# V stage of the up-projection from raw float32 weights, and squares added on VectorE ahead of one sum over partitions

## Chip, cores and metric

One Trainium2 chip, all 8 cores. Each core computes 256 of the 2048 tokens and all 1024 channels; there is no traffic between cores. The metric is device microseconds of the slowest core, median of several runs.

## What is computed

One decoder layer of a hybrid trunk: a short gated convolution as token mixer, then a gated convolutional FFN, both behind RMSNorm and modulated by shift, scale and gate from a conditioning vector. Everything is float32; D is 1024 and D_FF is 2816.

```python
mod = silu(c) @ ada_w + ada_b                 # 6 x 1024: sh1, sc1, gt1, sh2, sc2, gt2
h = rmsnorm(x, g1) * (1 + sc1) + sh1
b_gate, c_gate, xh = split(h @ sc_in, 3)
y = (b_gate * causal_dwconv(c_gate * xh, sc_conv)) @ sc_out      # 3 taps
x = x + gt1 * y
h = rmsnorm(x, g2) * (1 + sc2) + sh2
u, g = split(h @ ffn_up, 2)
x = x + gt2 * ((silu(causal_dwconv(u, ffn_conv)) * g) @ ffn_down)
```

## The kernel before

Channels lie on the 128 partitions, tokens (256 and up to 4 of halo) on the free dimension. Weights come in 98 units of 8 tiles of 128x128, in the order in which they are multiplied: 24 units for the input projection (`U_IN`), 8 for the out-projection (`U_OUT`, units 24 to 31), 44 for the up-projection (`U_UP`, from unit 32), 22 for the down-projection. SP alone issues every load, in program order, into a ring of seven raw slots (`RAW`), with 48 blocks of `ada_w` of the same size, 512 KB, mixed in (ring of eight).

To keep float32 precision, a unit is split: ScalarE (ACT) copies it to `w_hi` in the fp32r type, VectorE (DVE) makes `w_lo` as the difference (`split` on both engines). The activations are split the same way, and `product` issues three matmuls, hi·hi, hi·lo and lo·hi. Units in `RAW_UNITS` are not split: `raw_product` issues one matmul on float32 data, whose rows in the trace come in two records. A raw slot is free for its next load when `w_lo` is made (split units) or when TensorE (PE) has used it (raw units); `w_used` counts this, and the first matmul of unit n+1 says that unit n is done.

The order is written out by hand in steps: at step s, PE works on unit s, and ACT and DVE run what is listed for s, each in program order. Out-projection, for each output tile d: PE multiplies (`out_products`), and after d = 3, 4, ... adds up squares of an earlier tile over the partitions with three small matmuls (`sum_chunk`, into banks 4 to 6); DVE makes the new x (`add_mixer`, L695); ACT squares it (`square`, L412) and makes `v_hi`, the x times the norm's scale (`make_v_hi`, L493); DVE makes `v_lo` (`make_v_lo`, L701). In each of these steps DVE also splits one unit (L663) and multiplies one `ada` block with the condition (`add_up`, L601).

The v stage follows: the first six output tiles of the up-projection (`V_OUTS`) are multiplied with v, which is not yet divided by the norm's root, so that they can start before the root is known; `rescale` multiplies the results with it later. Units 32 to 35 hold output tiles 0 to 3, two input chunks each, units 36 and 37 tiles 4 and 5. The shift enters as two more columns of v (`make_v_shift_hi` on ACT, `make_v_shift_lo` on DVE, L707). Meanwhile the root is made: `take_mean` (DVE), a power on GpSimd, `spread_rstd` (PE, L906), `copy_rstd` (ACT). From it DVE and ACT make the normal h in hi and lo for the units from 38 on (`scale_h` L646, `make_h_hi` L466 and L467, `make_h_lo` L656), between splits of units 38 to 41. Unit 38 is the first that uses it, chunk by chunk.

`mixer_out_bank(d)` is d modulo 4: output tile d of the out-projection takes the bank of tile d-4 when DVE has read that.

## Time and profile before

| | |
|---|---|
| median of 3 runs | 322.13 us (321.55 to 324.46) |
| the profiled execution | 321.8 us |
| its span, first to last instruction of the slowest core (core 1) | 320.3 us; cores 317.5 to 320.3 us |
| PE busy | 302.3 us (94%) |
| DVE busy | 242.7 us (76%) |
| ACT busy | 166.6 us (52%) |
| DMA | 79.20 MB, mean 247 GB/s |

All times below are microseconds from the start of core 1's span. The profiled execution has 1.5 us outside the span. Matmuls overlap in the records: one starts every 0.12 us although its row shows 0.28 us, so their cost is read from one start to the next; the same holds, more weakly, for DVE and ACT.

### The profile page before, as it was taken

The page shows a single profiled execution, that of the slowest core. Times are in us where ns is not written, and L with a number is a line of the kernel's source. Part 1 is how long each engine was busy: PE and PEld are TensorE (multiplying, and loading weights), DVE is VectorE, ACT ScalarE, POOL GpSimd, SP SyncE. Part 2 cuts the span into 40 slices and gives each one's busy share as a digit, 9 for nine tenths or more (in the row PEclk, how much of TensorE's full clock was granted, in tenths as well). Part 3 has the DMA queues.
Part 4 walks back from the last instruction along what each step waited for, and adds up shares of the span by engine and source line. Part 5 has one row for each costly group of instructions (what it writes and reads, how often), then busy time and mean ns, then how long its engine had stood idle before and what let it go on. Part 6 is the DMA issues. An engine that isn't in the chain of part 4 may idle for free.

```text
span 320.3 us, 7024 instructions; the slowest of 8 cores (317.5 to 320.3 us)
## 1 busy us (share of the span) xinstructions
PE 302.3 (94%) x2440; PEld 294.3 (92%) x2440; DVE 242.7 (76%) x410; ACT 166.6 (52%) x296; POOL 3.9 (1%) x10
## 2 busy tenths in 40 slices
PE   6877679999999899989999999999999999999996
PEld 3866678999999899989999999999999999999996
DVE  0789984799989799999789999977887774445510
ACT  3446545544454577777486866546465563333300
POOL 1200000000000000100000000000000000000000
PEclk9999999999999999999999999999999999999999
DMA  6999999999999999975638677776486667755000
GB/s 179 305 324 336 337 343 311 328 328 337 339 337 299 341 331 342 332 256 163 216 113 295 232 270 244 278 257 237 167 293 190 192 202 230 225 183 132 31 23 17
DMA packets 22645, 79.20 MB, mean 247 GB/s; under 512 B 2513, under 2 KB 3665, under 8 KB 22610
## 3 DMA queue, kind: packets, MB, share of 16 engines
q1 hardware_dynamic: 22610, 78.75, 74.9%
q8 instruction: 20, 0.33, 0.5%
q14 instruction: 15, 0.12, 0.1%
HBM read 77.69 MB, written 1.05 MB: 246 GB/s over the span
## 4 chain that ended last, share of the span: by engine, by line
PE 68%; DMA 12%; DVE 9%; issue 6%; ACT 3%; SPq 1%; DVEq 0%; ACTq 0%
PE ps L867 21%; PE ps L871 20%; PE ps L870 20%; DMA ada<-ada_t 9%; PE ps L879 7%; DVE ada L601 4%; DMA cols_sb<-cols 3%; DVE w_lo L663 2%; DVE h_lo L656 1%; DVE x L695 1%; DVE h L646 1%; ACT w_hi L419 1%; DVE mid_lo L701 1%; ACT halo_shift L442 0%; ACT mid_hi L493 0%
## 5 line engine op out<-in xcount | busy, mean ns | idle before, releaser
L867 PE MATMUL ps<-h_hi,w_hi 128*128 128x258 f32 (+2 forms) x448 | 127.1, 284 | 8.7 <-DVE h_lo L637 8.3
L870 PE MATMUL ps<-h_lo,w_hi 128*128 128x258 f32 (+2 forms) x448 | 125.8, 281 | 0.0
L871 PE MATMUL ps<-h_hi,w_lo 128*128 128x258 f32 (+2 forms) x448 | 125.6, 280 | 0.0
L419 ACT ACTIVATE w_hi<-raw 128x1024 fp32r<-128x1024 f32 x92 | 96.4, 1051 | 36.1 <-PE ps L867 25.3
L663 DVE TENSOR_TENSOR w_lo<-raw,w_hi 128x1024 fp32r<-128x1024 f32 x92 | 111.1, 1218 | 3.0 <-ACT w_hi L419 2.6
L867 PEld LDWEIGHTS ps<-h_hi,w_hi 128*128 128x128 f32 x448 | 84.2, 188 | 10.2 <-issue 10.2
L871 PEld LDWEIGHTS ps<-h_hi,w_lo 128*128 128x128 f32 x448 | 84.5, 189 | 0.0
L870 PEld LDWEIGHTS ps<-h_lo,w_hi 128*128 128x128 f32 x448 | 84.1, 188 | 0.1
L867 PE MATMUL ps<-mid_hi,w_hi 128*128 128x256 f32 (+2 forms) x288 | 81.1, 281 | 1.9 <-DVE mid_lo L688 1.0
L870 PE MATMUL ps<-mid_lo,w_hi 128*128 128x256 f32 (+2 forms) x288 | 80.2, 278 | 0.0
L871 PE MATMUL ps<-mid_hi,w_lo 128*128 128x256 f32 (+2 forms) x288 | 80.2, 278 | 0.0
L601 DVE SCALAR_TENSOR_TENSOR ada<-ada,cond 128x1024 f32<-128x1024 f32 x48 | 57.8, 1217 | 0.6 <-DMA ada<-ada_t 0.6
L867 PEld LDWEIGHTS ps<-mid_hi,w_hi 128*128 128x128 f32 x288 | 54.1, 188 | 2.3 <-issue 2.3
L871 PEld LDWEIGHTS ps<-mid_hi,w_lo 128*128 128x128 f32 x288 | 54.1, 188 | 0.0
L870 PEld LDWEIGHTS ps<-mid_lo,w_hi 128*128 128x128 f32 x288 | 54.1, 188 | 0.0
L754 DVE SCALAR_TENSOR_TENSOR work<-ps,gate,x 128x256 f32<-128x256 f32 x8 | 3.9, 483 | 33.9 <-PE ps L871 33.9
L513 ACT ACTIVATE work<-ps,cols_sb 128x256 f32<-128x256 f32 x19 | 8.9, 469 | 24.9 <-PE ps L871 24.9
L728 DVE SCALAR_TENSOR_TENSOR work<-ps,cols_sb,work 128x256 f32<-128x256 f32 x19 | 9.1, 481 | 10.2 <-ACT work L513 10.2
L434 ACT ACTIVATE scale<-mod_sum,scale_bias,cols_sb 128x1 f32<-128x1 f32 x16 | 6.1, 383 | 16.4 <-DVE ada L601 16.4
L517 ACT ACTIVATE work<-work 128x256 f32<-128x256 f32 x22 | 9.2, 419 | 9.3 <-DVE work L731 9.0
L879 PE MATMUL ps<-more_h,raw 128*128 128x260 f32 (+1 forms) x48 | 11.4, 384 | 0.3 <-ACT more_h L451 0.3
L488 ACT ACTIVATE mid_hi<-work 128x258 fp32r<-128x258 f32 x8 | 3.2, 415 | 15.4 <-DVE work L684 15.4
(82 smaller groups left out, 213.3 us busy)
## 6 DMA issues: line engine op xcount, KB each, us to landing
raw<-weights SPq DMA_DIRECT2D x98, 512.0 KB, 6.1
ada<-ada_t SPq DMA_DIRECT2D x48, 512.0 KB, 15.4
x<-x_t SPq DMA_DIRECT2D x2, 520.0 KB, 5.1
out_t<-work SPq DMA_DIRECT2D x8, 128.0 KB, 3.5
cols_sb<-cols SPq DMA_DIRECT2D x1, 77.5 KB, 9.2
work<-c_row SPq DMA_DIRECT2D x1, 4.0 KB
```

What stands on the lines that cost most here:

```text
L419: act.activation(w_hi[:, n % SPLIT, :], raw[:, n % RAW, :], ACT.Copy).then_inc(w_hi_made, 1)
L434: act.activation(scale[:, stage, k:k + 1], mod_sum[:, v:v + 1], ACT.Identity, scale=cols[:, gain:gain + 1], bias=scale_bias[:, stage, k:k ...
L513: act.activation(z(f), u[:, HALO:N2], ACT.Copy, scale=cols[:, tap:tap + 1]).then_inc(u_tapped, 1)
L517: act.activation(z(f), z(f), ACT.Silu).then_inc(silu_made, 1)
L601: dve.scalar_tensor_tensor(out=block_of, in0=block_of, scalar=1.0, in1=cond[:], op0=ALU.mult, op1=ALU.mult, accum_out=mod_sum[:, v * NK + ...
L663: dve.tensor_tensor(w_lo[:, n % SPLIT, :], raw[:, n % RAW, :], w_hi[:, n % SPLIT, :].bitcast(F32), ALU.subtract).then_inc(w_lo_made, 1)
L728: dve.scalar_tensor_tensor(out=z(f), in0=u[:, 1:1 + OWN], scalar=tap(1), in1=z(f), op0=ALU.mult, op1=ALU.add).then_inc(u_tap1, 1)
L754: dve.scalar_tensor_tensor(out=result(d), in0=ps[:, down_bank(d), 0:OWN], scalar=gate[:, 1, d:d + 1], in1=x[:, d, 2 * HALO:N1], op0=ALU.mu ...
L867: first = pe.matmul(out_cols, hi, v_hi, start=start, stop=False)
L870: pe.matmul(out_cols, hi, v_lo, start=False, stop=False)
L871: op = pe.matmul(out_cols, lo, v_hi, start=False, stop=stop)
L879: return pe.matmul(ps[:, o % BANKS, 0:cut.stop - cut.start], raw[:, n % RAW, tile * P:(tile + 1) * P], h_in(k)[:, cut], start=k == 0, stop ...
```

## The change

`RAW_UNITS` takes in units 32 to 37, so that nothing splits them, and v is one float32 tensor (`v_rows`, in the memory of the convolution's work tiles), so that each of the 48 products of the v stage is one float32 matmul instead of three. `make_v_lo` and `make_v_shift_lo` go. The squares of the eight x tiles are added on DVE into one tile (`add_squares`), and PE sums that one over the partitions once, behind the first unit of the v stage. Each output tile of the out-projection has its own bank, `mixer_out_bank(d)` is d. `rescale` waits for the whole v stage, as its outputs lie where v lay.

```diff
-RAW_UNITS = (NK - 2, NK - 1, NK, NK + 1, 20, 22)
+RAW_UNITS = (NK - 2, NK - 1, NK, NK + 1, 20, 22) + tuple(range(U_UP, U_UP + V_OUTS))
...
+            return sq[:, 0 if d == 0 else 1 + (d - 1) % (SQ_RING - 1), 0:N2]
...
-            return d % SUMS
+            return d
...
                 act.wait_ge(x1_made, d + 1)
                 if d >= SQ_RING:
-                    act.wait_ge(summed, 1 + d - SQ_RING + 1)
-                act.activation(sq[:, d % SQ_RING, 0:N2], x[:, d, HALO:N1], ACT.Square).then_inc(squared, 1)
+                    act.wait_ge(squares_summed, d - SQ_RING + 1)
+                act.activation(sq_of(d), x[:, d, HALO:N1], ACT.Square).then_inc(squared, 1)
...
-                act.activation(v_hi[:, d, V_SHIFTS:V_N], x[:, d, HALO:N1], ACT.Copy, scale=scale[:, 1, d:d + 1]).then_inc(v_hi_made, 1)
+                act.activation(v_rows[:, d, V_SHIFTS:V_N], x[:, d, HALO:N1], ACT.Copy, scale=scale[:, 1, d:d + 1]).then_inc(v_ready, 1)
...
+            def add_squares(d):
+
+                dve.wait_ge(squared, d + 1)
+                if d > 1:
+                    dve.wait_ge(squares_summed, d - 1)
+                dve.tensor_tensor(sq[:, 0, 0:N2], sq[:, 0, 0:N2], sq_of(d), ALU.add).then_inc(squares_summed, 1)
...
-                dve.wait_ge(chunk_done, up_chunk(g))
+                dve.wait_ge(chunk_done, up_chunk(V_OUTS - 1))
...
-                for i in range(V_UNITS):
-                    if v_shift_step(i) == s - 1:
-                        make_v_shift_lo(i)
...
-                for j in blocks:
+                for j in blocks[:1]:
                     add_up(j)
-                for d in range(NK):
+                for d in range(1, NK):
                     if mixer_out_step(d) == s:
-                        make_v_lo(d)
+                        add_squares(d)
+                for j in blocks[1:]:
+                    add_up(j)
...
-                product(n, tile, ps[:, o, 0:V_N], v_hi[:, k, :], v_lo[:, k, :], k == 0, k == NK - 1, tile == 0)
+                op = pe.matmul(ps[:, o, 0:V_N], raw[:, n % RAW, tile * P:(tile + 1) * P], v_rows[:, k, :],
+                               start=k == 0, stop=k == NK - 1)
+                if tile == 0:
+                    op.then_inc(w_used, 1)
+                elif k == NK - 1:
+                    op.then_inc(chunk_done, 1)
...
-                    if d == OPEN:
-                        for i in range(OPEN - 2):
-                            sum_chunk(i)
-                    sum_chunk(d - 2)
...
-                take_unit(n)
+                pe.wait_ge(raw_loaded[n % RAW], 16 * (n // RAW + 1))
                 pe.wait_ge(v_ready, chunks[-1] + 1)
                 pe.wait_ge(v_shift_ready, i + 1)
                 for o in range(V_GROUP):
                     if i == 0:
-                        pe.wait_ge(x1_made, NK - SUMS + o + 1)
+                        pe.wait_ge(x1_made, o + 1)
                     for k in chunks:
                         v_product(n, o, k, o * V_CHUNKS + k % V_CHUNKS)
-                    if i == 0 and o == 0:
-                        sum_chunk(NK - 2)
-                    if i == 0 and o == 2:
-                        sum_chunk(NK - 1)
-                    if i == 1 and o == 2:
+                    if i == 0 and o == V_GROUP - 1:
+                        pe.wait_ge(squares_summed, NK - 1)
+                        sum_squares(1)
+                    if i == 1 and o == V_GROUP - 1:
                         spread_rstd(1)
```

How it moves instructions. DVE, before, from the out-projection's last tile (L695, new x of tile 7) to the first h (L646); L663 are splits, L601 the ada blocks, L701 `v_lo`:

```order
L695 SCALAR_TENSOR_TENSOR x<-ps,gate,x 128x258 [waits chunk_done,gate_made]
L663 TENSOR_TENSOR w_lo<-raw,w_hi 128x1024 [waits w_hi_made]
L601 SCALAR_TENSOR_TENSOR ada,mod_sum<-ada,cond 128x1024 [waits ada_loaded5]
L701 SCALAR_TENSOR_TENSOR mid_lo<-x,scale,mid_hi 128x258 [waits v_hi_made]
L626 TENSOR_SCALAR mean_sq<-ps 86x3 [waits summed]
L707 TENSOR_TENSOR mid_lo<-shift,mid_hi 128x2x2 [waits v_shift_hi_made]
L663 TENSOR_TENSOR w_lo<-raw,w_hi 128x1024 [waits w_hi_made]
L601 SCALAR_TENSOR_TENSOR ada,mod_sum<-ada,cond 128x1024 [waits ada_loaded6]
L663 TENSOR_TENSOR w_lo<-raw,w_hi 128x1024 [waits w_hi_made]
L601 SCALAR_TENSOR_TENSOR ada,mod_sum<-ada,cond 128x1024 [waits ada_loaded7]
L646 SCALAR_TENSOR_TENSOR h<-x,scale,rstd 128x258 [waits scale_made,rstd_copied]
```

The same stretch of DVE with the change (L704 is the new x, L603 an ada block, L629 `add_squares`, L635 the mean, L655 the first two h):

```order
L704 SCALAR_TENSOR_TENSOR x<-ps,gate,x 128x258 [waits chunk_done,gate_made]
L603 SCALAR_TENSOR_TENSOR ada,mod_sum<-ada,cond 128x1024 [waits ada_loaded5]
L629 TENSOR_TENSOR sq<-sq 128x258 [waits squared,squares_summed]
L635 TENSOR_SCALAR mean_sq<-ps 86x3 [waits summed]
L603 SCALAR_TENSOR_TENSOR ada,mod_sum<-ada,cond 128x1024 [waits ada_loaded6]
L603 SCALAR_TENSOR_TENSOR ada,mod_sum<-ada,cond 128x1024 [waits ada_loaded7]
L655 SCALAR_TENSOR_TENSOR h<-x,scale,rstd 128x258 [waits scale_made,rstd_copied] x2
```

The splits are gone, the last square is added behind the ada block of buffer 5, and the mean now stands ahead of the blocks of buffers 6 and 7.

PE at the start of the v stage with the change (L911 are v products, L890 the sum of squares, L899 the spread of the root; before, three matmuls stood for each product, and a sum behind every tile of the out-projection from the fourth on):

```order
L911 MATMUL ps<-work,raw 128x260 [waits raw_loaded4,v_ready,v_shift_ready,x1_made]
L911 MATMUL ps<-work,raw 128x260
...
L890 MATMUL ps<-ones,sq 86x1 [waits squares_summed]
L890 MATMUL ps<-ones,sq 86x1 x2
L911 MATMUL ps<-work,raw 128x260 [waits raw_loaded5,v_ready,v_shift_ready]
L911 MATMUL ps<-work,raw 128x260 x7
L899 MATMUL ps<-ident,rstd_col 128x86 [waits rstd_made]
L899 MATMUL ps<-ident,rstd_col 128x86 x2
L911 MATMUL ps<-work,raw 128x260 [waits raw_loaded6,v_ready,v_shift_ready]
```

The single sum stands between the first and the second unit of the stage, with four more units behind the spread.

SP's queue, the loads of units 37 to 47 up to an ada block, before:

```order
L359 DMA raw<-weights 128x1024 [waits w_lo_made] x11
L364 DMA ada<-ada_t 128x1024 [waits ada_done]
L359 DMA raw<-weights 128x1024 [waits w_lo_made] x4
L364 DMA ada<-ada_t 128x1024 [waits ada_done]
L359 DMA raw<-weights 128x1024 [waits w_lo_made] x4
```

and with the change:

```order
L361 DMA raw<-weights 128x1024 [waits w_lo_made] x2
L361 DMA raw<-weights 128x1024 [waits w_used] x6
L361 DMA raw<-weights 128x1024 [waits w_lo_made] x3
L366 DMA ada<-ada_t 128x1024 [waits ada_done]
L361 DMA raw<-weights 128x1024 [waits w_lo_made] x4
```

Nothing changes its place, but the six loads of units 39 to 44 now wait for PE instead of DVE.

## Rows read from the trace of the kernel before

**Rows 1.** Windows: us, busy us (count) of each engine, clock, DMA share, GB/s
```profile
113.00:136.50 23.50, 22.83 (x204) 22.41 (x203) 22.32 (x42) 17.36 (x39) 0.85 (x1) 1.00 1.00 334
136.50:153.50 17.00, 15.66 (x127) 15.12 (x126) 15.97 (x35) 12.49 (x28) 0.00 (x0) 1.00 0.64 206
153.50:170.00 16.50, 16.50 (x144) 16.50 (x143) 13.06 (x33) 11.03 (x21) 0.00 (x0) 1.00 0.49 175
```

**Rows 2.** PE timeline (start us, us, instruction), out-projection with sums of squares
```profile
113.70 0.28 PE L871 MATMUL ps<-mid_hi,w_lo 128*128 128x258 f32 x1
114.12 1.30 PE L893 MATMUL ps<-ones,sq 128*86 128x1 f32 x12
115.29 0.36 PE L867 MATMUL ps<-mid_hi,w_hi 128*128 128x258 f32 x1
...
118.25 0.55 PE L893 MATMUL ps<-ones,sq 128*86 128x1 f32 x6
118.66 0.36 PE L867 MATMUL ps<-mid_hi,w_hi 128*128 128x258 f32 x1
```

**Rows 3.** PE timeline, v stage and the unit behind it
```profile
128.76 0.37 PE L867 MATMUL ps<-mid_hi,w_hi 128*128 128x260 f32 x1
...
135.49 0.80 PE L906 MATMUL ps<-ident,rstd_col 86*128 86x86 f32 x6
136.08 0.37 PE L867 MATMUL ps<-mid_hi,w_hi 128*128 128x260 f32 x1
...
149.59 0.28 PE L867 MATMUL ps<-h_hi,w_hi 128*128 128x258 f32 x1
...
153.34 0.28 PE L867 MATMUL ps<-h_hi,w_hi 128*128 128x256 f32 x1
```

**Rows 4.** PE timeline, output tile 22, multiplied with raw weights
```profile
94.67 1.48 PE L879 MATMUL ps<-h,raw 128*128 128x260 f32 x6
...
97.99 0.47 PE L867 MATMUL ps<-h_hi,w_hi 128*128 128x258 f32 x1
98.30 0.28 PE L870 MATMUL ps<-h_lo,w_hi 128*128 128x258 f32 x1
```

**Rows 5.** DVE timeline, one step of the out-projection; first and last h
```profile
117.65 0.48 DVE L695 SCALAR_TENSOR_TENSOR x<-ps,gate,x 128x258 f32<-128x258 f32 x1
118.04 1.22 DVE L663 TENSOR_TENSOR w_lo<-raw,w_hi 128x1024 fp32r<-128x1024 f32 x1
119.18 1.22 DVE L601 SCALAR_TENSOR_TENSOR ada<-ada,cond 128x1024 f32<-128x1024 f32 x1
...
120.32 0.48 DVE L701 SCALAR_TENSOR_TENSOR mid_lo<-x,scale,mid_hi 128x258 fp32r<-128x258 f32 x1
120.72 0.48 DVE L695 SCALAR_TENSOR_TENSOR x<-ps,gate,x 128x258 f32<-128x258 f32 x1
...
139.41 0.48 DVE L646 SCALAR_TENSOR_TENSOR h<-x,scale,rstd 128x258 f32<-128x258 f32 x1
...
152.28 0.48 DVE L656 SCALAR_TENSOR_TENSOR h_lo<-h,shift,h_hi 128x256 fp32r<-128x256 f32 x1
```

**Rows 6.** ACT timeline, a split and the h behind it
```profile
140.39 1.06 ACT L419 ACTIVATE w_hi<-raw 128x1024 fp32r<-128x1024 f32 x1
141.36 0.28 ACT L466 ACTIVATE h_hi<-h,halo_shift 128x2 fp32r<-128x2 f32 x1
```

**Rows 7.** Tile ada, SP's issues from 109 to 116 us
```profile
L364 SPq DMA_DIRECT2D ada<-ada_t x3: 486/780/1005, 109.8 to 115.9; - x3
DMA to landing us min/median/max: 18.4/18.5/18.9
```

**Rows 8.** Tile raw, SP's issue of 122.9 us
```profile
L359 SPq DMA_DIRECT2D raw<-weights x1: 328/328/328, 122.9 to 122.9; - x1
DMA to landing us min/median/max: 15.0/15.0/15.0
```

**Rows 9.** Tile raw, SP's five issues from 147.4 to 163.5 us
```profile
DMA to landing us min/median/max: 3.1/3.8/4.8
```

More of the change, by code:

```diff
@@ L235, in build_program @@
         V_N = V_SHIFTS + N2
-        V_AT = H_ROW - V_N
-        v_cols = slice(NK * H_ROW, 2 * NK * H_ROW)
-        v_hi = mid_hi[:].rearrange("p f n -> p (f n)")[:, v_cols].rearrange("p (k n) -> p k n", n=H_ROW)[:, :, V_AT:H_ROW]
-        v_lo = mid_lo[:].rearrange("p f n -> p (f n)")[:, v_cols].rearrange("p (k n) -> p k n", n=H_ROW)[:, :, V_AT:H_ROW]
+        assert V_N == ROW
+        v_rows = work[:, 0:NK * ROW].rearrange("p (k n) -> p k n", n=ROW)
         c_row = work[0:1, NK // 2 * PAIR:NK // 2 * PAIR + D]
@@ L337, in v_shift @@
             columns = shift[:, 1, ks].rearrange("p (k n) -> p k n", n=1).broadcast_to([P, V_CHUNKS, V_SHIFTS])
-            return columns, v_hi[:, ks, 0:V_SHIFTS], v_lo[:, ks, 0:V_SHIFTS]
+            return columns, v_rows[:, ks, 0:V_SHIFTS]
         def groups_of(stage):
@@ L456, in make_first_h_hi, with make_v_shift @@
                 act.activation(h_hi[:, k, :], h_in(k), ACT.Copy).then_inc(h_hi_made, 1)
-            def make_v_shift_hi(i):
-                columns, hi, _ = v_shift(i)
+            def make_v_shift(i):
+                columns, out_of = v_shift(i)
                 act.wait_ge(shift_made, NK + V_CHUNKS * (i + 1))
-                act.activation(hi, columns, ACT.Copy).then_inc(v_shift_hi_made, 1)
+                act.activation(out_of, columns, ACT.Copy).then_inc(v_shift_ready, 1)
             def make_h_hi(k):
@@ L696, in add_mixer @@
                                          op0=ALU.mult, op1=ALU.add).then_inc(x1_made, 1)
-            def make_v_lo(d):
-                dve.wait_ge(v_hi_made, d + 1)
-                dve.scalar_tensor_tensor(out=v_lo[:, d, V_SHIFTS:V_N], in0=x[:, d, HALO:N1], scalar=scale[:, 1, d:d + 1],
-                                         in1=v_hi[:, d, V_SHIFTS:V_N].bitcast(F32), op0=ALU.mult, op1=ALU.subtract).then_inc(v_ready, 1)
-            def make_v_shift_lo(i):
-                columns, hi, lo = v_shift(i)
-                dve.wait_ge(v_shift_hi_made, i + 1)
-                dve.tensor_tensor(lo, columns, hi.bitcast(F32), ALU.subtract).then_inc(v_shift_ready, 1)
             def rescale(f):
@@ L887, in first_product, with sum_squares @@
                     op.then_inc(w_used, 1)
-            def sum_squares(stage, slot, first, last):
+            def sum_squares(stage):
                 groups, size = groups_of(stage)
                 for g in range(groups):
-                    op = pe.matmul(ps[0:size, SUMS + g, 0:1], sq[:, slot, g * size:(g + 1) * size], ones[:, 0:1],
-                                   start=first, stop=last)
+                    op = pe.matmul(ps[0:size, SUMS + g, 0:1], sq[:, 0, g * size:(g + 1) * size], ones[:, 0:1],
+                                   start=True, stop=True)
                 op.then_inc(summed, 1)
-            def sum_chunk(d):
-                pe.wait_ge(squared, d + 1)
-                sum_squares(1, d % SQ_RING, d == 0, d == NK - 1)
             def spread_rstd(stage):
```

24 lines of the change are left out of this document (11 added, 13 removed).

## The prediction

> **What bounds the kernel now.** I first cut the span into windows. From 153.5 us on PE is busy without a gap at full granted clock, with DMA at half its share, and the list of PE's waits has none that begins after 153 us; so whatever moves the start of unit 39, at 153.34 us [rows 3], moves the end by as much. Ahead of that, between 113 and 136.5 us, three things are near their limit together: PE 22.83 of 23.5 us, DVE 22.32, and DMA at a share of 1.00 [rows 1]. From 136.5 to 153.5 us DVE is still at 15.97 of 17 us, and DMA has room, 0.64. The change touches nothing that runs before 113 us. So the whole question is at what time unit 39 starts, and three chains compete for it: PE's own work, the data that PE waits for from DVE and ACT, and loads that arrive in the order of SP's queue.
>
> Then the timelines. PE in the out-projection: products, a block of sums, products [rows 2]. DVE: each step is new x, split, ada block, `v_lo`, from 117.65 to 120.72 us, 3.07 us [rows 5], and PE's step is 3.37 us (115.29 to 118.66 [rows 2]). Last, tile by tile, the time from issue to landing of the loads.
>
> **PE's own work.** The tile d = 3 ends at 113.70 + 0.12 = 113.82 us, and the next starts at 115.29: the first two sums cost 1.47 us. A tile of 24 matmuls takes 118.25 - 115.29 = 2.96 us, of which 0.08 is the slow start behind a sum, so 2.88; the step is 3.37, so each later sum costs 0.49 [rows 2]. Without them the v stage starts at 113.82 + 4 x 2.88 = 125.34 us instead of 128.76 [rows 3], 3.42 us earlier. It can start then: unit 32 asks for v of tiles 0 and 1 alone, made in step 26, and for raw weights. Units 30 and 31 need DVE's splits; that of unit 31 ends at 120.72 + 0.40 + 1.14 = 122.26 us [rows 5] for a start at 122.46. The margin is 0.2 us (0.4 for unit 30), and I price it at nothing; a miss costs its own size (rival 5).
>
> The own bank for each tile frees PE from a wait for x of tile d-4. It never showed as a wait, so it is worth nothing in itself; what it allows is that unit 32 no longer waits for the last x tiles.
>
> Each product of the v stage was three matmuls, 0.36 us. A raw one is in the trace: eight of them, of the same 260 columns, run from 94.67 to 97.99 us, and the next product loses another 98.30 - 97.99 - 0.12 = 0.19 us, so 3.51 us for eight, 0.439 each [rows 4]. 48 products cost 6 x 3.51 = 21.06 us where they cost 17.3; the change pays 3.8 us there. One sum stays, 0.41 us (118.25 to 118.66 [rows 2]), and one spread, 0.59 (135.49 to 136.08 [rows 3]). Both were there before; two sums within the v stage go.
>
> The Trainium skill, FP8 and Floating Point Precision, TensorE Precision Notes, says that true float32 takes four passes through the array. Against three passes of the split form that would be 0.481 us a product, 5.8 us dearer than before in all, and the sum below would come out at no gain. This case's row has 0.439, because each of the three matmuls costs more than its share of columns; the row is used.
>
> **What PE waits for.** The sum needs the last `add_squares`. I take an addition at the 0.40 us of the `v_lo` it replaces (120.32 to 120.72 [rows 5]); a plain addition of two tiles is no dearer, and 0.34 would change nothing here. Step 27 and 28 of DVE keep their 3.07 us: x of step 28 starts at 120.72, step 29 at 123.79. From step 29 on there is no split, 1.14 us less (118.04 to 119.18): step 30 starts at 125.72, step 31 at 127.65, and its ada block could run at 128.05. But that block is the one which SP issued at 109.8 us, with 18.4 us to landing: 128.2 us [rows 7]. Then 1.14 + 0.40: the squares are complete at 129.75, and PE has them at 129.85. PE finished unit 32 at 125.34 + 3.51 = 128.85. So a new stall of 1.0 us.
>
> Then: sum to 130.26, unit 33 to 133.77, spread to 134.36 (mean and power hide behind unit 33: GpSimd's part is 0.85 us [rows 1] and 3.5 are there), four units to 148.4. Unit 38, 2.88 us if h is there, and 0.08 for its slow start: unit 39 at 151.36 instead of 153.34. **The sum is 2.0 us less.**
>
> **Is h there?** Before, PE got the last h at 152.76 (152.28 + 0.48 [rows 5]), 0.9 us late; DVE began h at 139.41. With the change the root is copied at about 135.5 at the latest (the spread shows 0.80 us from its start at 133.77 [rows 3], and ACT's copy of one row is an operation of under half a microsecond). The two ada blocks ahead of h land at 112.8 + 18.9 = 131.7 and 115.9 + 18.5 = 134.4 [rows 7], so DVE is free for h at 135.5, 3.9 us earlier. ACT, however, splits unit 38 ahead of its first part of h, and the load of 38 lands at 122.9 + 15.0 = 137.9 [rows 8]. The split takes 0.97 us (140.39 to 141.36 [rows 6]), so ACT's first h is at 138.9 instead of 141.36, and the last `h_lo` at 152.76 - 2.46 = 150.3. PE asks for it at 148.4 + 7 x 0.36 = 150.9. It fits by 0.6 us; beyond it each microsecond is paid in full. Removed on DVE in this stretch: one split (unit 37) and the waits for ACT's shift, both cover for that.
>
> Behind the `w_used` wait of SP stand the loads of 39 to 44 in order, then 45 to 47 and an ada block. Unit 39 is issued at 130.3, 40 at 134.4, 41 at 137.9, 42 at 141.4. The backlog is gone by then and a load takes 3.1 to 4.8 us [rows 9], so 41 is there by 142.7; ACT comes to split it only behind h of chunk 5, some 4 us ahead of the last h, about 146. Hidden.
>
> After unit 39 the stage is shifted as a whole. `rescale` waited behind the last h and one split and still does; v is finished at 148.4, ahead of it: nothing. ACT's squares wait for additions two tiles back: nothing. Six splits on ACT: ACT has room, nothing.
>
> Against the profiled execution, 321.8 - 2.0 = 319.8 us. The median of the runs, 322.13, lies 0.3 above it, so I say 320.1.
>
> **Rivals.**
> 1. Everything on time: the loads land a microsecond sooner, or DVE finds its block there. Then the stall of 1.0 us goes, and the gain is 3.0 us: 319.1. For it: on PE alone the sum is that. Against: the three landings are 18.4 to 18.9 us in a queue at share 1.00, and nothing ahead of them is changed.
> 2. Raw products cost four thirds of three: 2.0 us more, no gain, 322.1. Against: rows 4. The Trainium skill's page above is the rule that would give this.
> 3. Weight supply behind the stage: loads 44 to 48 now start in a burst at 148.4, after PE's use, where they were spread before. If unit 44 or 45 is split too late for PE, the 2.0 us are given back one for one, down to nothing: about 321.8. For it: up to six loads stand in one queue. Against: PE wants unit 44 at 165 us, 17 us after the issue.
> 4. Slower: the released loads land late. ACT takes its work in order, and if the load of unit 41, issued at 137.9, takes L us, then h is complete at 137.9 + L + 2.7 (split, two parts of h, one `h_lo`). Up to L = 10.3 nothing happens; from 12.3 on the kernel is slower than before; at the 15.0 us that the load of 122.9 took [rows 8] the last h comes at 155.6, 4.7 us late, and the time is 320.1 + 4.7 = 324.8. For it: loads issued until 123 us took that. Against: the queue is shorter by six loads at that time, and rows 9.
> 5. The change doesn't shorten what it says: PE without its sums runs into DVE's splits of units 30 and 31, and the v stage starts later than 125.34. For it: DVE's step of 3.07 us is longer than the 2.88 that PE then needs, and the margins are 0.4 and 0.2 us. Against: from unit 32 on no split is needed, so PE can lose no more than DVE is late by then; if every step of DVE is 0.4 us longer (a wait of an addition for ACT's square), that is some 1 us: 321.1.
>
> **Chances.** Forecast with its own range of 319.3 to 321.0: 0.60. Rival 1 0.17, rival 2 0.04, rival 3 0.06, rival 4 0.07, rival 5 0.06. Unknown costs: the raw product 0.435 to 0.445 each (0.5 us in all), landings 1 us either way, the h chain 0.6 early to 1.5 late. The range of 318.8 to 322.5 takes in rivals 1, 2, 3 and 5 and leaves out 4 and the better half of 1. A measurement of this kernel can tell about 1% from no change, 3.2 us. More than 3.2 us faster needs rival 1 and something besides: 0.14. Slower by more than 3.2 us needs most of rival 4: 0.06. The rest is 0.80.
>
> **What will show it.** Right: in the changed kernel's PE timeline the v stage starts at about 125.3; eight raw products take 3.5 us; the sum of squares stands behind a wait of about 1 us for DVE; the first and the last h come some 3.9 and 2.4 us earlier; PE has no wait after unit 39. DVE's block of step 31 starts when its load lands. Wrong: a wait of PE for `w_lo` in the out-projection (rival 5); waits of ACT for raw loads of 40 or 41, and of PE for h (rival 4); waits of PE for `w_lo` from unit 42 on (rival 3); raw products at 0.48 (rival 2); a prompt sum (rival 1).

## The result and the profile after

The changed kernel takes 326.43 us (median of 12 executions), the kernel before 323.63 us on the same chip (12 executions); the ratio is 1.0092, with a 95% interval of 1.0058 to 1.0127. It is slower by 0.9%, where I forecast 0.6% faster; the time is outside the range of 318.8 to 322.5 us. In some executions several cores run at a visibly lower granted clock; these are left out of every ratio below.

The profiled execution took 325.55 us. The cores, with the mean granted clock of each:

```profile
core 0: 322.6 us, clock 1.000
core 1: 320.3 us, clock 0.995
core 2: 319.3 us, clock 1.000
core 3: 324.0 us, clock 0.995
core 4: 322.4 us, clock 1.000
core 5: 319.0 us, clock 0.999
core 6: 320.8 us, clock 0.995
core 7: 323.3 us, clock 1.000
```

The eight cores run the same program, and three of them (0, 4 and 7), all at clock 1.000, are 3 to 4 us longer than core 2, at the same clock. In the kernel before, the profiled cores lay between 317.5 and 320.3 us. So one core's timeline doesn't explain this result, and I read two.

**Up to unit 39.** The stages of [rows 1], now on core 3, the slowest, in windows (us, busy us and count of PE, PEld, DVE, ACT, POOL, then clock, DMA share, GB/s):

```profile
113.00:136.50 23.50, 21.67 (x143) 19.88 (x142) 17.93 (x34) 12.38 (x35) 1.85 (x1) 0.93 0.97 323
136.50:153.50 17.00, 17.00 (x91) 15.13 (x91) 13.07 (x33) 11.82 (x28) 0.00 (x0) 1.00 0.43 134
153.50:170.00 16.50, 16.50 (x142) 16.50 (x141) 14.24 (x31) 11.83 (x23) 0.00 (x0) 1.00 0.99 318
```

DVE has come down from 22.32 to 17.93 us in the first window, and PE no longer stands still in the second. New are a clock of 0.93 in the first and a DMA share of 0.99 in the third, the burst of six loads. What answers to [rows 3], in PE's timeline of core 3:

```profile
124.55 3.67 PE L911 MATMUL ps<-work,raw 128*128 128x260 f32 x16
130.05 0.59 PE L890 MATMUL ps<-ones,sq 128*86 128x1 f32 x6 [1.83 <-DVE sq L629]
130.51 5.44 PE L911 MATMUL ps<-work,raw 128*128 128x260 f32 x16
135.78 0.46 PE L899 MATMUL ps<-ident,rstd_col 86*128 86x86 f32 x3
...
153.36 0.28 PE L864 MATMUL ps<-h_hi,w_hi 128*128 128x256 f32 x1
```

The v stage starts at 124.55 us. Eight products (16 records) take 3.67, and then PE waits 1.83 us for the summed squares. The second unit of eight takes 5.44. The windows around it say why, first core 3, then core 2, at the columns above:

```profile
131.50:135.00 3.50, 3.50 (x10) 2.79 (x9) 1.47 (x3) 0.57 (x2) 1.41 (x1) 0.53 0.95 327
```

```profile
131.50:135.00 3.50, 3.50 (x19) 3.06 (x18) 1.32 (x3) 0.57 (x2) 0.85 (x1) 1.00 0.93 307
```

On core 3 the granted clock is 0.53 there, almost all of the window at 1.2 GHz, half of full speed, and PE gets 10 records done where core 2 gets 19 done at full clock. The fall lasts 3.4 us and comes 1.7 us behind the end of the wait. Cores 1, 3 and 6 show it, and cores 0, 2, 4, 5 and 7 don't, though 0, 2 and 7 waited as long (2.0, 2.0 and 2.15 us). It costs 5.44 - 3.75 = 1.7 us, as the same unit takes 3.75 us on core 2.

Who makes PE wait is in DVE's timeline of core 3; the first line is the ada block of step 30, and brackets hold the idle time before a line and what ended it:

```profile
124.86 1.23 DVE L603 SCALAR_TENSOR_TENSOR ada<-ada,cond 128x1024 f32<-128x1024 f32 x1
...
128.33 1.23 DVE L603 SCALAR_TENSOR_TENSOR ada<-ada,cond 128x1024 f32<-128x1024 f32 x1 [1.50 <-DMA ada<-ada_t]
129.48 0.08 DVE L603 DVE_READ_ACCUMULATOR ada<-ada,cond 128x1 f32 x1
129.48 0.43 DVE L629 TENSOR_TENSOR sq<-sq 128x258 f32<-128x258 f32 x1
```

This is the mechanism that I had priced: the block lands, at 128.33 us where I had 128.2, the last addition runs behind it, and PE waits.

**From unit 39 on.** PE runs without a gap to the end in both kernels. On core 0 of the changed kernel:

```profile
151.88 0.28 PE L864 MATMUL ps<-h_hi,w_hi 128*128 128x256 f32 x1
...
257.37 0.28 PE L864 MATMUL ps<-mid_hi,w_hi 128*128 128x256 f32 x1
...
319.44 0.28 PE L868 MATMUL ps<-mid_hi,w_lo 128*128 128x256 f32 x1
```

and on core 2:

```profile
152.28 0.28 PE L864 MATMUL ps<-h_hi,w_hi 128*128 128x256 f32 x1
...
256.29 0.28 PE L864 MATMUL ps<-mid_hi,w_hi 128*128 128x256 f32 x1
...
316.02 0.28 PE L868 MATMUL ps<-mid_hi,w_lo 128*128 128x256 f32 x1
```

Core 0 starts unit 39 0.4 us ahead of core 2 and does its last matmul 3.42 us behind it. The up-projection takes 105.49 us against 104.01, the down-projection 62.07 against 59.73: together 3.8 us. No wait, no lower clock and no other instruction lies between the two. The counts in one window of 50 us show the same. Core 0, then core 2, clock 1.00 in both:

```profile
260.00:310.00 50.00, 50.00 (x427) 50.00 (x426) 23.10 (x25) 16.98 (x16) 0.00 (x0) 1.00 0.50 145
```

```profile
260.00:310.00 50.00, 50.00 (x443) 50.00 (x442) 22.60 (x24) 16.39 (x16) 0.00 (x0) 1.00 0.43 142
```

PE gets 427 matmuls of 256 columns done, or 443: one each 117.8 ns or 113.3 ns by their starts, in the down-projection. In the up-projection, where units of 258 and of 256 columns take turns, those of 256 come each 117.7 or 114.1 ns and those of 258 each 119.9 or 120.4. I call these the slow pace and the fast pace. In this execution cores 0, 3, 4 and 7 have the slow one from unit 39 to the end, and the other four the fast one. In the profiled execution of the kernel before all eight had the fast one from unit 41 on, core 0 for example:

```profile
260.00:310.00 50.00, 50.00 (x444) 50.00 (x443) 22.19 (x24) 15.98 (x16) 0.00 (x0) 1.00 0.45 142
```

So the difference of the two profiled executions comes out in full. Slowest core after 324.0 us, before 320.3, or 3.7. Unit 39 starts at 153.36 us on the one and 153.34 on the other [rows 3]: nothing. From unit 39 to the last matmul: 105.48 + 62.07 against 104.01 + 59.73, or 3.8 us. The forecast 2.0 us ahead of unit 39 are missing on this core, and 3.8 us behind it are new. Nor are the 2.0 us on the other cores: over all eight, unit 39 starts at 152.65 us on average (151.7 to 153.9), where it started at 151.8 (150.6 to 153.3), 0.9 us later.

### The profile page after: what moved, and what is told of

It reads as the page before. It is cut to its first block, busy times and chain, and to the rows that moved or that the text cites. A ratio compares the mean times of both kernels' runs of the same rounds, so it can differ in the third digit from the quotient of the medians.

```text
span 324.0 us, 6803 instructions; the slowest of 8 cores (319.0 to 324.0 us)
## 1 busy us (share of the span) xinstructions
PE 307.7 (95%) x2350; PEld 297.0 (92%) x2350; DVE 235.2 (73%) x399; ACT 160.8 (50%) x290; POOL 4.9 (2%) x10
## 4 chain that ended last, share of the span: by engine, by line
PE 61%; DMA 14%; DVE 11%; ACT 6%; issue 5%; SPq 1%; DVEq 0%; ACTq 0%
PE ps L864 18%; PE ps L867 18%; PE ps L868 17%; DMA ada<-ada_t 11%; PE ps L911 6%; DVE ada L603 5%; DMA cols_sb<-cols 3%; DVE w_lo L672 3%; ACT w_hi L421 3%; PE ps L876 2%; ACT h_hi L458 1%; DVE work L689 1%; DVE work L686 1%; ACT sq L453 1%; ACT h L453 1%
## 5 line engine op out<-in xcount | busy, mean ns | idle before, releaser
L421 ACT ACTIVATE w_hi<-raw 128x1024 fp32r<-128x1024 f32 x86 | 90.1, 1051 | 35.0 <-PE ps L864 27.3
L672 DVE TENSOR_TENSOR w_lo<-raw,w_hi 128x1024 fp32r<-128x1024 f32 x86 | 103.8, 1218 | 2.6 <-ACT w_hi L421 2.2
L864 PE MATMUL ps<-mid_hi,w_hi 128*128 128x256 f32 (+1 forms) x240 | 67.7, 282 | 0.0
L867 PE MATMUL ps<-mid_lo,w_hi 128*128 128x256 f32 (+1 forms) x240 | 67.5, 281 | 0.0
L868 PE MATMUL ps<-mid_hi,w_lo 128*128 128x256 f32 (+1 forms) x240 | 67.5, 281 | 0.0
L603 DVE SCALAR_TENSOR_TENSOR ada<-ada,cond 128x1024 f32<-128x1024 f32 x48 | 57.9, 1219 | 3.8 <-DMA ada<-ada_t 3.7
L864 PEld LDWEIGHTS ps<-mid_hi,w_hi 128*128 128x128 f32 x240 | 45.8, 191 | 0.0
L868 PEld LDWEIGHTS ps<-mid_hi,w_lo 128*128 128x128 f32 x240 | 45.2, 188 | 0.0
L867 PEld LDWEIGHTS ps<-mid_lo,w_hi 128*128 128x128 f32 x240 | 45.1, 188 | 0.0
L911 PE MATMUL ps<-work,raw 128*128 128x260 f32 x96 | 23.3, 405 | 0.0
L911 PEld LDWEIGHTS ps<-work,raw 128*128 128x128 f32 x96 | 19.2, 202 | 3.2
```

Of the source, the lines that this page charges most:

```text
L421: act.activation(w_hi[:, n % SPLIT, :], raw[:, n % RAW, :], ACT.Copy).then_inc(w_hi_made, 1)
L603: dve.scalar_tensor_tensor(out=block_of, in0=block_of, scalar=1.0, in1=cond[:], op0=ALU.mult, op1=ALU.mult, accum_out=mod_sum[:, v * NK + ...
L672: dve.tensor_tensor(w_lo[:, n % SPLIT, :], raw[:, n % RAW, :], w_hi[:, n % SPLIT, :].bitcast(F32), ALU.subtract).then_inc(w_lo_made, 1)
L864: first = pe.matmul(out_cols, hi, v_hi, start=start, stop=False)
L867: pe.matmul(out_cols, hi, v_lo, start=False, stop=False)
L868: op = pe.matmul(out_cols, lo, v_hi, start=False, stop=stop)
```

## The experiments

The theory after the result (P, for pace; it is theory A of most expectations below): the fast or the slow pace is set, core by core and execution by execution, about where PE's stream enters the up-projection, and the change makes the slow one common, because PE no longer waits for h in unit 38 of all cores. Rivals: the cause of the lost time is the stall and the fall of the clock behind it; raw products or their values slow what follows; or the pace is chance with the same odds in every kernel.

**First group.** These four ran on a chip that grants less clock: the unchanged kernel took 341.05 us there, at a mean clock of 0.91 per core.

`e1_before` is the kernel before, without an edit.

> The kernel before, unchanged, to see how the spans of single cores spread over its executions. In the changed kernel's profile four of eight cores (0, 3, 4, 7) issue matmuls of 256 columns every 0.1177 us from unit 39 to the end, the other four every 0.1133 us as all eight cores did before; over the 1056 such matmuls that is 3.8 to 4.7 us of a core's span. Theory A (the change sets this pace off): here all cores stay at 0.1133, spans 317 to 320.5 us, ratio 1.000. Theory B (it comes by chance, with or without the change): here too some cores have spans above 321.5 us, in most executions, and the profile shows 0.1177 in some cores.

Measured 341.1 us, ratio 0.9995 (0.9979 to 1.0011), as no change should give.

`e2_squares_first`:

```diff
-                for j in blocks[:1]:
-                    add_up(j)
                 for d in range(1, NK):
                     if mixer_out_step(d) == s:
                         add_squares(d)
-                for j in blocks[1:]:
+                for j in blocks:
                     add_up(j)
```

> The change, but each add_squares stands ahead of the ada block of its step on VectorE. In the changed kernel PE waits 1.8 to 2.1 us for the last addition, which stands behind an ada block whose load lands late (0.99 and 1.03 us of waits for it on core 2), and three cores (1, 3, 6) fall to 1.2 GHz for 3.4 us right behind that wait, which costs them 1.5 us more. Theory A: the wait falls to 0 to 1.0 us, no core falls to 1.2 GHz at 131 us, and unit 39 starts 1 to 2 us sooner on all cores (150.5 to 151.5 us); the slow pace of 256-column matmuls stays in some cores, so the time is 1 to 2 us under the changed kernel's, 324.5 to 325.5, ratio to before 1.003 to 1.006. Theory C (the slow pace comes from the wait or the clock's fall): with the wait gone all cores run at 0.1133 us and the time is 319 to 321, ratio 0.99.

Measured 346.19 us, ratio 1.0141 (1.0119 to 1.0163). No core waits for the squares, as expected, and none falls to 1.2 GHz there; but that is not shown to be the edit's doing, as `e3_wait_h`, without this edit, has no such wait on this chip either. The time answers to neither theory, since the changed kernel was not measured here.

`e3_wait_h`, PE waits for the whole of h ahead of unit 38:

```diff
             pe.wait_ge(rstd_copied, 2)
+            pe.wait_ge(h_ready, 2 * NK)
             for o in range(V_OUTS, UP_OUTS):
```

> The change, but PE waits for all eight chunks of h ahead of unit 38, so that it stands still for about 1 us (0.5 to 1.3) between the last raw product and the first split one. Before, PE had two gaps inside unit 38 (0.17 and 0.55 us); the changed kernel has none from the spread to the end. Theory A (PE keeps the pace with which it enters unit 39, and a gap ahead of it gives the fast one): all cores at 0.1133 us, spans 317 to 321.5, time 322 to 324 with the clock's fall on some cores, ratio 0.995 to 1.000, although a wait of 1 us is added. Theory D (the raw products or chance set the pace): four cores or so stay at 0.1177, and the time is 1 us above the changed kernel's, 327, ratio 1.012.

Measured 347.42 us, ratio 1.0160 (1.0128 to 1.0192). Here PE was so late at unit 38 that h was complete, and the added wait took no time; the run tells nothing of the pace.

`e4_sums_only`, the kernel before with the sums and banks of the change, and v still split:

```diff
-            return d % SUMS
+            return d
...
-                    if d == OPEN:
-                        for i in range(OPEN - 2):
-                            sum_chunk(i)
-                    sum_chunk(d - 2)
...
+                    if i == 0 and o == V_GROUP - 1:
+                        pe.wait_ge(squares_summed, NK - 1)
+                        sum_squares(1)
```

> Only the second half of the change: squares added on VectorE, one sum, one bank per output tile; v stays split in hi and lo and units 32 to 37 are split. VectorE has 7 additions more than before and no splits less, so by the step times it makes the last square 1.5 to 2.5 us later against PE, which is 3.4 us earlier: PE waits 3 to 4 us at the sum, and h comes at the time of before or 1 to 2 us later. Theory A (a gap at unit 38 gives the fast pace): PE waits for h in unit 38, so all cores are at 0.1133 and the time is that of before or up to 2 us more, ratio 1.000 to 1.008. Theory D by the raw products: the same. Theory B: slow cores appear here as in before.

Measured 344.89 us, ratio 1.0099 (1.0076 to 1.0122). PE waits for the squares as long as expected, 2.7 to 3.6 us, and on six of eight cores (0 to 5) the granted clock falls to 1.2 GHz for 3.4 or 6.8 us, late in the wait or within 1.7 us of its end. Core 2, its wait, and a window behind it:

```profile
139.20 0.59 PE L907 MATMUL ps<-ones,sq 128*86 128x1 f32 x6 [3.19 <-DVE sq L632]
```

```profile
139.90:143.30 3.40, 3.40 (x18) 3.40 (x18) 3.40 (x6) 1.53 (x4) 1.85 (x1) 0.51 0.82 278
```

But on this chip the clock is lower in other stretches too. The stretch from 125 to 150 us on core 0 of the kernel before, of `e2_squares_first` and of `e4_sums_only` (columns as above, the clock is the third from the end):

```profile
125.00:150.00 25.00, 25.00 (x220) 25.00 (x220) 23.24 (x44) 18.07 (x43) 0.85 (x1) 1.00 0.92 293
```

```profile
125.00:150.00 25.00, 25.00 (x145) 22.86 (x144) 16.62 (x35) 12.15 (x37) 1.75 (x1) 0.88 0.69 233
```

```profile
125.00:150.00 25.00, 21.42 (x160) 21.23 (x159) 23.38 (x45) 16.96 (x39) 1.85 (x1) 0.83 0.86 282
```

Full clock for the first, 0.88 and 0.83 for the others. All three edits lose 1.0 to 1.6% there, whatever they do to the waits; that the clock is the reason is argued from these windows, not shown. One point carries over: in `e4_sums_only`, with no raw product in the v stage, cores 0 to 3 had full clock from unit 39 to 177 us and the slow pace in it (117.7 to 117.8 ns, read by starts), and core 5 had it from 168 us. In the kernel before, on the same chip (`e1_before`), no core had it throughout the first stretch behind unit 39 (113.9 to 115.3 ns). Raw products aren't needed for it. Later in these executions the pace changes with the granted clock: the stretches at full clock on core 0 of `e4_sums_only` have 117.8, 113.5, 117.7, 114.2, 113.7, 117.8 and 113.3 ns.

**Second group.** These ran on a chip whose clock stayed full on most cores; the kernel before took 321.96 us there (29 executions, 320.67 at the least).

`f1_after` is the changed kernel again.

> The changed kernel, unchanged, again, so that the three others of this group have its cores on the same chip beside them. Theory A (the pace of the 256-column matmuls of the up and down projections, 113.3 or 117.8 ns, is set where TensorE's stream enters units 39 to 41; in the kernel before, two short waits of 0.17 and 0.55 us in unit 38 set the fast pace on all eight cores, and the change takes them away): some cores at 117.8 ns from unit 39 to the end, others at 113 to 114, slowest core some 3 us above the kernel before, ratio about 1.009. Theory B (which pace a core gets is chance, whatever the kernel): the kernel before must then show slow cores as often as this one, and the ratio comes from the v stage alone (unit 39 starts 0.9 us later): 1.003.

It has no ratio, since in each of its 8 executions some cores had a mean clock of 0.91. Of the profiled one cores 0 to 5 can be read: 0, 2 and 4 had the slow pace, 1, 3 and 5 the fast one. All six had waited for the squares, and the length of the wait doesn't sort them: 0.77, 1.40 and 0.48 us on the slow ones, 1.36, 0.95 and 0.61 on the fast.

`f2_gap`, which brings back a wait where the kernel before had one:

```diff
                     if o == V_OUTS:
                         pe.wait_ge(h_ready, NK + k + 1)
+                        if k == NK - 1:
+                            pe.wait_ge(rescaled, 1)
```

> The changed kernel with a wait added on TensorE in unit 38, ahead of its last product, for VectorE's first rescale: it makes a gap of about 1 us where the kernel before waits for h. It can only delay TensorE at that place. Theory A: all eight cores at 113 to 114 ns from unit 41 on; the gap costs up to 1 us and the pace gives back 3.8 us on the slowest core: 1.0 to 3.5 us faster than the changed kernel alone, ratio to before 0.998 to 1.006. Theory B or a pace set earlier by the raw products: slow cores stay, and it is 0 to 1 us slower than the changed kernel, ratio 1.009 to 1.013.

Compared were two executions of 13, 322.25 and 324.88 us; ratio 1.0012 (0.9926 to 1.0098), which is too wide to tell. The wait, in PE's timeline of core 0, ahead of the last product of unit 38:

```profile
150.46 0.28 PE L868 MATMUL ps<-h_hi,w_lo 128*128 128x258 f32 x1
151.71 0.36 PE L864 MATMUL ps<-h_hi,w_hi 128*128 128x258 f32 x1 [0.97 <-DVE work L716]
```

Seven cores have it, and all seven have the fast pace. Core 7 had a fall of the clock in the v stage, came to unit 38 late, did not wait there, and is the only one with the slow pace. Its window, the first here, answers to that of core 0 behind it:

```profile
260.00:310.00 50.00, 50.00 (x427) 50.00 (x426) 23.83 (x26) 17.40 (x17) 0.00 (x0) 1.00 0.47 153
```

```profile
260.00:310.00 50.00, 50.00 (x444) 50.00 (x443) 22.45 (x24) 16.24 (x16) 0.00 (x0) 1.00 0.49 142
```

`e5_raw_only`, the raw v stage, with sums on PE tile by tile and four banks as before:

```diff
-            return d
+            return d % SUMS
...
+                    sum_chunk(d - 2)
...
-                        pe.wait_ge(squares_summed, NK - 1)
-                        sum_squares(1)
```

> The v stage from raw weights alone: the sums of squares stay on TensorE tile by tile and the out-projection's outputs share four banks, as before. The stage starts where it started before (3.4 us of sums stay), its 48 products take 21.3 us where they took 17.3, so unit 38 starts about 4 us later than before and the waits for h in it are gone. Theory A: unit 39 starts about 3 us later than before and, without the gaps, slow-pace cores appear (3.8 us more on them): ratio 1.015 to 1.022. Theory B: 3 us alone, 1.009. If the 1.2 GHz stretches of 3.4 us on three cores come from TensorE's 2 us wait for the summed squares, none shows here.

Measured 322.84 us, ratio 0.9974 (0.9934 to 1.0014): no change, where both theories had it slower by 0.9% or more. Unit 38 has no wait, as expected, and a typical core ends 1.1 us later than before (320.15 against 319.0, in the table below), but all cores have the fast pace; that makes up for it, since the kernel before has slow cores in some executions. Theory P, in the form that a wait in unit 38 is what makes the pace fast, falls with this run. What this kernel has instead is no wait of PE on any core from 115 us on (three cores stop for 0.12 to 0.14 us at 113 to 114 us, for ACT's squares), and no core shows the 1.2 GHz fall in the v stage either. It also lacks the half of the change that `e4_sums_only` has, which is the other thing that sets the two apart.

`f3_sum_later`, the changed kernel with the sum and the spread half a unit later:

```diff
-                    if i == 0 and o == V_GROUP - 1:
+                    if i == 1 and o == 1:
                         pe.wait_ge(squares_summed, NK - 1)
                         sum_squares(1)
-                    if i == 1 and o == V_GROUP - 1:
+                    if i == 2 and o == 1:
                         spread_rstd(1)
```

> The changed kernel with the product that sums the squares moved behind output 1 of the second v unit (half a unit, 1.9 us later) and the spread of rstd half a unit later too. VectorE's late last addition then has 1.9 us more. The wait of 1.8 to 2.1 us on TensorE shrinks to under 0.4 us, the 3.4 us at 1.2 GHz on three cores go with it (1.7 us there), unit 38 starts 1.5 to 2 us earlier (3.5 on those three cores) and h, which depends on the sum, now comes late for it: a wait in unit 38 of up to 1 us is back. Theory A: with that wait back all cores have the fast pace; unit 39 starts at about 151, time 318.5 to 321 beside 321.8 to 323.6 before, ratio 0.990 to 0.999. If the wait in unit 38 doesn't come back: slow pace on some cores, ratio 1.000 to 1.006.

Seven executions were compared, 319.29 to 323.79 us; ratio 0.9955 (0.9895 to 1.0015). On core 0 the stall is gone:

```profile
124.54 5.42 PE L911 MATMUL ps<-work,raw 128*128 128x260 f32 x24
129.80 0.55 PE L890 MATMUL ps<-ones,sq 128*86 128x1 f32 x6
130.21 1.56 PE L911 MATMUL ps<-work,raw 128*128 128x260 f32 x6
```

On core 2 it isn't, and core 2 is the one with the slow pace:

```profile
124.96 5.42 PE L911 MATMUL ps<-work,raw 128*128 128x260 f32 x24
131.19 0.59 PE L890 MATMUL ps<-ones,sq 128*86 128x1 f32 x6 [0.81 <-DVE sq L629]
```

Cores 1, 3 and 7 have 0.46 to 0.54 us between two matmuls of the v stage at 136 us, where 0.22 is usual, and kept the fast pace; and unit 38 waits for h on core 3 alone, 0.41 us from start to start where 0.12 is usual.

The executions were then counted, not only the profiled ones. Every execution lists each core's span, and for cores at a mean clock of 0.998 or more the spans of a kernel fall into two groups some 4 us apart. On this chip:

| kernel | cores counted | in the longer group | median of the shorter, us | of the longer |
|---|---|---|---|---|
| before | 200 | 14 (7%) | 319.0 | 322.7 |
| `f1_after` | 29 | 16 (55%) | 317.8 | 321.65 |
| `f2_gap` | 43 | 2 (5%) | 318.7 | 322.45 |
| `e5_raw_only` | 76 | 0 | 320.15 | - |
| `f3_sum_later` | 82 | 15 (18%) | 317.0 | 321.2 |

One core of the kernel before, at 321.1 us, lies between its groups and is counted with the shorter. The table leaves out cores with a short fall of the clock. In `f2_gap` these were 18 more (mean 0.992 to 0.998), and 6 of them ended above 323 us. Core 7 of its profile is one, late at unit 38; core 1 is another, but its fall was at 22 us, and it had the wait and the fast pace, so the mean clock doesn't tell where a fall was. Counted with them, at least 8 of 61 cores of `f2_gap` were in the longer group, and at least 20 of 36 of `f1_after`. In the comparison that gave the result, on its own chip, it is 33 of 58 cores (57%) for the changed kernel. So "chance with the same odds in every kernel" is wrong: 14 of 200 against 16 of 29 and 0 of 76. And part of the forecast gain is there on this chip: a typical core of the shorter group ends 1.2 us earlier than before, 317.8 against 319.0. On the chip of the result it is 318.3 (25 cores) against 318.7 (the seven such cores of the profiled execution before). The kernel's time is that of the longest of eight cores, though. With 7% in the longer group about half of all executions have none (0.93 to the eighth is 0.56; of the 27 executions of the kernel before at full clock 15 were below 322 us and the other 12 between 323.3 and 325.5). With 55% practically none is without (0.45 to the eighth is 0.002).

**Third group.** It was to take the last forms apart, and ran on a third chip, again with a lower granted clock, where the kernel before took 339.6 us. There are no ratios from it.

`g3_raw_wait`, the raw v stage alone with a wait added in it:

```diff
+                    if i == 1 and o == 1:
+                        pe.wait_ge(ada_done, 5 * NK)
```

> Raw v stage alone (which had the fast pace of 113.3 ns on each of its 76 core runs at full clock, though unit 38 has no wait in it), with one wait added: TensorE waits in the second v unit, behind its second output, for VectorE's last ada block, some 1.6 us. Theory W (a wait in the v stage, ended by work that waits for a transfer, leaves the pace of the products from unit 39 on to chance): 30 to 70% of cores are 3.8 us longer than the others, ratio to the raw v stage alone 1.015 (1.6 us of wait and 3.8 of pace), some 327.5 us where before has 321.6. Theory S (it is the sum in one product with the outputs in eight banks, not the wait): all cores fast, 1.6 us more than the raw stage alone: ratio about 1.005 to it, 324 us. If the clock falls behind such a wait, some cores show 1.2 GHz for 3.4 us after 135 us, 1.7 us more on them.

Measured 346.51 us: PE was behind DVE in that stretch, the added wait took no time on any core, and theories W and S stay untested.

`g1_first_later`, the edits of `e2_squares_first` and `f3_sum_later` together:

> The changed kernel with the sum's product half a unit later and the additions of squares ahead of the ada block in VectorE's order, so that TensorE has no wait in the first two v units at all. Both theories: no wait for squares, no stretch at 1.2 GHz behind it. A wait of up to 0.5 us at the fourth v unit for the last shift column, which hangs on the last ada block's transfer, stays on some cores. Theory W: slow cores become rarer than the 15 of 82 with the sum later alone, but those with that wait (about half) can still have them: 5 to 15%; fast cores end at 316 to 317.5, runs without a slow core at 319 to 320, ratio 0.985 to 0.995. Theory S: as many slow cores as in the changed kernel, 16 of 29.

Measured 342.79 us. No core waits from 113 us to the end, as expected, but nor does any in `g4_later_gap`, which leaves the additions where they were.

`g4_later_gap`, the edits of `f3_sum_later` and `f2_gap` together:

> The changed kernel with the sum's product and the spread half a unit later, and with the wait of some 1.2 us for VectorE's first rescale ahead of the last product of unit 38. If a wait there, ended by a chain that began with TensorE's own products, sets the fast pace again: no slow cores at all; unit 39 starts at 150.8 to 151.6; all cores 317.5 to 318.7, time 320.0 to 321.0 in every run, ratio 0.990 to 0.996. If the pace stays chance behind it: 10 to 20% slow cores as with the sum later alone.

Measured 342.62 us; the wait in unit 38 didn't arise, since PE came late.

`g5_sums_only`, the kernel of `e4_sums_only`:

> The squares added by VectorE, one sum on TensorE and a bank for each output; the v stage from splits as before. TensorE's v stage starts 2.4 us earlier than before (half of the cores) and waits 1 to 2 us for the summed squares; unit 38 starts 1 to 2 us earlier than before, and h, tied to the sum, comes about as early, so that the wait for h in unit 38 stays on some cores and goes on others. Theory W: slow pace on 20 to 50% of cores, ratio 1.000 to 1.010. If neither wait in the v stage nor the pace appears: 2 us faster, 0.993.

Measured 343.13 us. PE waits for the squares on all eight cores, 2.7 to 3.5 us, and late in each wait or just behind it the granted clock falls to 1.2 GHz for 3.4 or 6.8 us. In its stretch of 125 to 150 us core 0 was at 0.77 of full clock and at 0.89 from 150 to 175 us:

```profile
125.00:150.00 25.00, 22.32 (x157) 22.14 (x156) 22.28 (x41) 16.57 (x37) 1.85 (x1) 0.77 0.78 266
150.00:175.00 25.00, 25.00 (x198) 25.00 (x197) 21.29 (x53) 17.02 (x36) 0.00 (x0) 0.89 0.51 166
```

On this chip the pace changes more than once within one execution, at changes of the clock, so spans say nothing of it. The first stretch behind unit 39 can be read, though: on the six cores of `g5_sums_only` that have full clock from there (2 to 7) it is 117.7 ns. With `e4_sums_only` that makes ten such cores with the single sum and without raw products, all ten slow, against none of eight in the kernel before on the first chip. So the half of the change with the single sum is the likely one, though each of the ten also had a wait of 3.0 to 3.6 us and a fall to 1.2 GHz ahead of it. What else the group adds: on a chip that grants less, all these variants are 3 to 7 us above the kernel before.

## Why the prediction was wrong

- **"Whatever moves the start of unit 39 moves the end by as much."** This is the step that failed. I took the 164 us behind unit 39 as a constant, since PE is busy there without a gap at full clock. It is one of two lengths, 163.7 or 167.6 us (104.0 + 59.7, 105.5 + 62.1). A PE that is busy at full clock has no room for waits, but it isn't thereby at one pace. I had one core's profile; the other seven would not have shown it either, since all eight were fast.
- **"The sum is 2.0 us less."** This failed too, ahead of unit 39. All eight cores wait for the summed squares, so what counts is when PE gets them, and what follows. On core 3 they come at 130.05 us where I had 129.85, the fall of the clock behind them costs 1.7 us, and 0.1 more is spread over the rest: unit 39 at 153.36 instead of 151.36, the whole 2.0. Over the eight cores the squares come at 130.4 us on average. And 153.34, from which I took off 2.0, was core 1, the latest of the eight before; their average was 151.8, only 0.4 us behind my 151.36.
- **The stall of 1.0 us.** The mechanism is as forecast, a block's landing that DVE waits for, with the last addition and PE behind it. The size is wrong: 1.8 to 2.15 us on six cores, 0.85 on two. On core 3 PE had finished unit 32 at 128.2 us where I had 128.85, and got the squares 0.2 us later than I had.
- **Nothing behind the stall.** Missed: I put no cost behind it, and on three of eight cores the clock falls to 1.2 GHz for 3.4 us, 1.7 us more.
- **The v stage starts 3.42 us earlier.** Too much for the average core: it starts at 125.1 us (124.55 to 126.0) where it was 127.45, 2.4 us earlier. Half of the missing microsecond was never there to gain. On six of the eight cores before, the sums cost 2.8 us; on core 1, which I read, they cost 3.4, as PE there stopped for ACT's squares at 114 us. The other half is that the out-projection, ahead of which nothing was changed, started 0.5 us later in this execution. It cost nothing in the end, since every core then waited. PE shows no wait for splits there, so rival 5 didn't come. The first two sums on core 2 of the kernel before take 0.87 us to the next product, where [rows 2] has 1.17:

```profile
113.20 1.01 PE L893 MATMUL ps<-ones,sq 128*86 128x1 f32 x12
114.07 0.36 PE L867 MATMUL ps<-mid_hi,w_hi 128*128 128x258 f32 x1
```

- **Raw products at 0.439 us.** Right: by their starts they take 0.438 us, and the last four units of the stage 13.87 us where I had 14.04. Rival 2 is out; the Trainium skill's rule of four passes (FP8 and Floating Point Precision, TensorE Precision Notes), set against the 0.36 us of the split form's three, would have given an estimated 0.481.
- **h fits by 0.6 us.** Right: no core waits in unit 38; on core 2 the last `h_lo` starts at 149.74 us.
- **Rival 4, released loads late, and rival 3.** Neither came: PE has no wait behind the squares on any core. The result is on the slower side for another reason than the one that I had there.
- **The time before.** The median that I aimed from, 322.13, was of three executions; 12 gave 323.63, all but one between 321.55 and 326.59.

What is shown, and what stays open. Shown: the two paces, their price of 3.8 us a core, the odds in five kernels, and that raw products alone don't make the slow one common (none of 76 cores in `e5_raw_only`) and aren't needed for it (`e4_sums_only`, `g5_sums_only`). Argued, not shown: that of the change it is the half with the single sum (its runs were on chips of lower clock); which part of that half, the wait for the squares, the banks or the additions; that a wait of PE in the v stage makes the pace chance (in `e5_raw_only` no core waits and none is slow; in `f3_sum_later` the slow core is the one that waited longest, but in `f1_after` the length of the wait doesn't sort the cores); and that a wait just ahead of unit 39 mostly brings back the fast one (seven of seven cores in the profile of `f2_gap`, all eight before, though 7% of cores before were slow). The fall of the clock is not what sets the pace: cores 1 and 6 of the changed kernel had it and were fast, 0, 4 and 7 didn't and were slow. The run that would have told more, a wait added to the raw v stage at full clock, did not get its wait. What in PE holds the pace is open too. So is which of the combined versions is best: `f3_sum_later` has the shortest cores of all, 2.0 us below those of the kernel before, and its ratio of 0.9955 still has 1 within its interval.

## What to carry to other kernels

On several cores the time is a maximum, so look at every core's span over many executions before and after a change. Two groups of spans at the same clock mean that odds have changed, and a median of three hides that. Before calling a gapless stretch constant, count instructions in a fixed window on several cores. A stall that was cheap by the sum can be dear by what follows it: here a wait of 2 us was followed by a half clock on three of eight cores and by the slower pace on four. And one core's timeline, the slowest's above all, prices a wait that the others may not have.

## What the runs showed of the hardware

- Matmuls of 256 columns in the split form are issued one each 113.3 or 117.8 ns at full granted clock in the down-projection (114.1 or 117.7 in the up-projection), on different cores of one execution; the records' own durations, 0.28 us, look alike. Without a wait or a change of the clock the pace held for 164 us. Those of 258 columns take about 120 ns at either. At changes of the granted clock it changed too: 117.8, 113.5, 117.7 and 114.2 ns in the first four stretches at full clock on core 0 of `e4_sums_only`.
- Behind a wait of 1.8 us, ended at 130 us, the granted clock was 1.2 GHz for 3.4 us on three of eight cores of the changed kernel, and not on three others that had waited 1.97 to 2.15 us. At waits of 2.7 to 3.6 us in `e4_sums_only` and `g5_sums_only` it was 1.2 GHz for 3.4 or 6.8 us, beginning late in the wait or within 2 us of its end, on 14 of 16 cores.
- Chips differ: on the chips of the first and third group the mean granted clock of a core was 0.84 to 0.97. On the first, the three edits of the v stage had 0.74 to 0.88 in the stretch of 125 to 150 us, where the kernel before had 0.99 or 1.00, and lost 1.0 to 1.6%.
